# Index logits in tiles of four heads by 32 queries, summed over the heads by bursts of four 128x32 matmuls

**Trace summary.** The page is one execution under the profiler, slowest core; times in us unless marked ns, Lnnn a source line. Parts: engine busy times, 40 slices in busy tenths (PEclk is TensorE's granted clock), DMA queues, the critical chain, the costliest instruction groups (busy, mean ns, idle before and its releaser), DMA issues.

```text
span 2155.9 us, 52879 instructions; the slowest of 8 cores (2146.5 to 2155.9 us)
## 1 busy us (share of the span) xinstructions
PE 1934.3 (90%) x17956; PEld 1259.1 (58%) x17956; DVE 1206.9 (56%) x2337; ACT 1237.3 (57%) x2700; POOL 222.8 (10%) x217
## 2 busy tenths in 40 slices
PE   0058989999999999999999989899999999989999
PEld 0035444748575756657584758567667668644444
DVE  5575112364756757575757675656666545655343
ACT  0127225688887877777777765767755665631000
POOL 0010202100101010101001001010111011420000
PEclk9979998999999999999999999999999999999999
DMA  9986323211213122222112123343443223684554
GB/s 286 326 248 204 101 74 84 61 35 43 55 27 75 26 52 47 51 50 48 41 36 50 37 57 71 103 109 90 118 110 87 53 60 81 158 239 131 156 154 142
DMA packets 255410, 214.13 MB, mean 99 GB/s; under 512 B 27441, under 2 KB 220337, under 8 KB 253105
## 3 DMA queue, kind: packets, MB, share of 16 engines
q1 hardware_dynamic: 241330, 189.77, 33.4%
q10 hardware_dynamic: 13824, 20.98, 2.6%
HBM read 185.55 MB, written 25.17 MB: 98 GB/s over the span
## 4 chain that ended last, share of the span: by engine, by line
PE 76%; DVE 7%; issue 6%; ACT 4%; DMA 4%; SPq 2%; DVEq 0%; ACTq 0%; POOL 0%; POOLq 0%
PE ps L1199 19%; PE ps L1203 16%; PE ps L1180 10%; PE ps L1250 5%; PE ps L1271 5%; PE ps L1260 5%; PE ps L1219 5%; PE ps L1123 5%; DMA hT<-w_ada 3%; PE ps L1227 2%; ACT P L746 2%; PE ps L1209 1%; DVE RP L860 1%; DVE P L1016 1%; DVE hT L895 1%
## 5 line engine op out<-in xcount | busy, mean ns | idle before, releaser
L746 ACT ACTIVATE P<-ps,small 128x128 bf16<-128x128 f32 (+2 forms) x1088 | 465.7, 484 | 210.3 <-PE ps L1219 127.8
L1203 PE MATMUL ps<-hT,W 128*128 128x512 bf16 x2048 | 518.6, 383 | 25.6 <-DVE RP L970 17.7
L1199 PE MATMUL ps<-W,hT 128*128 128x128 bf16 x8192 | 531.6, 219 | 0.1
L1199 PEld LDWEIGHTS ps<-W,hT 128*128 128x128 bf16 x8192 | 482.4, 98 | 25.2 <-issue 4.3
L790 ACT ACTIVATE M<-ps 128x512 bf16<-128x512 f32 (+3 forms) x640 | 337.2, 543 | 120.2 <-PE ps L1260 102.6
L606 POOL CAST W<-stg 128x1024 bf16<-128x1024 f32 (+1 forms) x150 | 176.3, 1201 | 1521.2 <-PE ps L1199 692.9
L1203 PEld LDWEIGHTS ps<-hT,W 128*128 128x128 bf16 x2048 | 192.0, 98 | 221.0 <-issue 40.4
L1016 DVE TENSOR_TENSOR P<-P,mask 128x512 bf16<-128x512 bf16 (+1 forms) x320 | 209.8, 664 | 171.9 <-ACT P L746 170.4
L1048 DVE TENSOR_SCALAR_CACHE_REDUCE M<-RI,small 128x384 uint8<-128x384 f32 (+7 forms) x196 | 282.3, 1472 | 0.1
L1250 PE MATMUL ps<-RP,P 128*128 128x129 bf16 x2176 | 228.9, 220 | 24.7 <-DVE P L1016 12.5
L1250 PEld LDWEIGHTS ps<-RP,P 128*128 128x128 bf16 x2176 | 165.5, 98 | 113.6 <-issue 37.8
(11 more groups left out here) (125 smaller groups left out, 1956.8 us busy)
## 6 DMA issues: line engine op xcount, KB each, us to landing
stg<-w_in SPq DMA_DIRECT2D x144, 512.0 KB, 6.2
hT<-w_ada SPq DMA_DIRECT2D x32, 1024.0 KB, 23.2
M<-w_ada SPq DMA_DIRECT2D x64, 256.0 KB, 2.8
bmT<-x SPq DMA_DIRECT2D x42, 256.0 KB, 3.6
out<-sd ACTq DMA_DIRECT2D x42, 256.0 KB, 3.8
RI<-x SPq DMA_DIRECT2D x10, 1024.0 KB, 19.0
stg<-w_out SPq DMA_DIRECT2D x16, 512.0 KB, 7.0
M<-w_out SPq DMA_DIRECT2D x16, 512.0 KB, 7.9
```

The source lines that it names most:

```text
L746: ins = e.activation(out=Pt[k % 4][:, lo:hi], in_=PS[n % 3][:, lo:hi], func=AF.Exp, bias=biasc[:, bcol:bcol + 1], scale=1.0)
L1199: ins = e.matmul(out=bank[:, qh * 128:(qh + 1) * 128], lhsT=hT[:, dh, tb * 128:(tb + 1) * 128], rhs=W[r][:, dh, :], start=(dh == 0), stop= ...
L1203: ins = e.matmul(out=bank, lhsT=W[r][:, dh, :], rhs=hT[:, dh, i * 512:(i + 1) * 512], start=(dh == 0), stop=(dh == 15))
```

**Old kernel.**

| | before |
|---|---|
| time, median of 3 runs (us) | 2154.25 (2154.21 to 2158.45) |
| span of the profiled execution (us) | 2155.9 (cores 2146.5 to 2155.9) |
| PE busy | 1934.3 us, 90% |
| PE weight loads busy | 1259.1 us, 58% |
| VectorE busy | 1206.9 us, 56% |
| ScalarE busy | 1237.3 us, 57% |
| GpSimd busy | 222.8 us, 10% |
| chain that ended last, by engine | PE 76%, DVE 7%, issue 6%, ACT 4%, DMA 4% |
| PE idle until, 340 to 1230 us, largest | DVE line 970: 14.6 us; ACT line 790 via line 1271: 2.6 us |

**Computes.**

```python
logits = einsum('bqhd,bsd->bqhs', qic, k_idx) * IDX_DIM ** -0.5
score = einsum('bqh,bqhs->bqs', wc, relu(logits)) * IDX_HEADS ** -0.5
score = where(causal, score, NEG_INF)
_, sel = top_k(score, 256)          # k, v, softmax and PV follow on the selected keys
```

**Change tried.** The index queries are stored so that one 128-row tile holds four heads by 32 queries, not one head by 128 queries. A logit matmul has the same size as before. The sum over heads of one chunk is now four bursts, and each burst is four matmuls with 128x32 stationaries, whose outputs go to partitions 0 to 31, 32 to 63, 64 to 95 and 96 to 127 of the bank. A burst comes after the second logit tile behind its own four, and increments one semaphore. The evicted tiles have eight buffers in place of three.

```diff
 def index_scores(p):
+    late = []
     for tb in (p, 15 - p):
         for ch, (c0, cw) in enumerate(chunks(128 * (tb + 1))):
-            cost = 0.06 + cw / 2400.0
-            yield cost, ("L", tb, ch, 0)
-            yield cost, ("L", tb, ch, 1)
-            for h in range(16):
-                if h < 14:
-                    yield cost, ("L", tb, ch, h + 2)
-                yield cost, ("A", tb, ch, h)
+            for n in range(16):
+                yield 0.06 + cw / 2400.0, ("L", tb, ch, n)
+                if late and n % 4 == 1:
+                    yield late.pop()
+                if n % 4 == 3:
+                    late.append((0.3 + cw / 2400.0, ("A", tb, ch, n // 4)))
+        yield late.pop()
...
-    rts = [M[:, 512 * i:512 * (i + 1)] for i in range(3)]
+    rts = [M[:, 512 * i:512 * (i + 1)] for i in range(3)] + [RI[:, 15872 + 512 * i:15872 + 512 * (i + 1)] for i in range(5)]
...
 # TensorE, L
-    e.matmul(out=bank[:, 0:cw], lhsT=qi[slot][:, h // 2, :], rhs=(kiT, kiT_hi)[h % 2][:, ch * 512:ch * 512 + cw],
+    hg, g = divmod(h, 4)
+    col = 512 * (hg // 2) + 128 * g
+    e.matmul(out=bank[:, 0:cw], lhsT=qi[slot][:, col:col + 128], rhs=(kiT, kiT_hi)[hg % 2][:, ch * 512:ch * 512 + cw],
              start=True, stop=True).then_inc(*t_ring.up(n))
 # TensorE, A
-    e.wait_ge(*a_ring.at(RING[p, "L", tb, ch, h]))
-    e.matmul(out=acc[:, 0:cw], lhsT=dgs[0 if tb < 8 else 1][:, h, :], rhs=rts[nl % 3][:, 0:cw], start=(h == 0),
-             stop=(h == 15)).then_inc(*t_acc.up(nl))
+    e.wait_ge(*a_ring.at(RING[p, "L", tb, ch, 4 * hg + 3]))
+    for g in range(4):
+        ins = e.matmul(out=acc[32 * g:32 * g + 32, 0:cw], lhsT=dgs[0 if tb < 8 else 1][:, 4 * g + hg, :],
+                       rhs=rts[(nl + g) % 8][:, 0:cw], start=(hg == 0), stop=(hg == 3))
+    ins.then_inc(*t_acc.up(tb, ch, hg))
 # ScalarE, eviction of L
-    if nl >= 3:
-        e.wait_ge(*t_acc.at(nl - 3))
-    e.activation(out=rts[nl % 3][:, 0:cw], in_=PS[n % 3][:, 0:cw], func=AF.Relu)
+    if nl >= 8:
+        e.wait_ge(*t_acc.at(*BURSTS[nl // 4 - 2]))
+    e.activation(out=rts[nl % 8][:, 0:cw], in_=PS[n % 3][:, 0:cw], func=AF.Relu)
 # VectorE: the weights folded once to (4 heads x 32 queries), by 16 copies; the stationaries of a block
+    for g in range(4):
+        for hl in range(4):
+            e.tensor_copy(out=dst, in_=src)      # wtok quarter g -> wfold quarter hl
...
-    e.tensor_tensor(out=dgs[slot], in0=ident_bf.unsqueeze(1).to_broadcast([128, 16, 128]), ...)
+    e.tensor_tensor(out=dgs[slot], in0=fold.unsqueeze(1).to_broadcast([128, 16, 32]), ...)
 # ScalarE, prologue: index queries evicted in the new order, 8 stores of 512 KB in place of 32 of 128 KB
-    e.activation(out=Pt[n % 4], in_=PS[4 + n % 2], func=AF.Identity)
+    dst = qib[4 * c + tc].rearrange("p (a l q) -> p a l q", a=16, l=4)[:, :, l, :]
+    e.activation(out=dst, in_=PS[4 + n % 2].rearrange("p (a q) -> p a q", a=16), func=AF.Identity)
```

More of the change, by code:

```diff
@@ L246 @@
 CHUNKS = list(CHUNK)
+BURSTS = [(_tb, _ch, _hg) for _tb, _ch in CHUNKS for _hg in range(4)]
 BANK = {}
@@ L261, in build_nc @@
 def build_nc():
-    nc = bass.Bass("TRN2", target_bir_lowering=False)
+    nc = bass.Bass("TRN2", target_bir_lowering=False, dynamic_dma_scratch_size=8192)
     def dram(n, s, dt=F32, kind="ExternalInput"):
@@ L279, in build_nc @@
     biasc_d = dram("biasc", [128, 176])
-    cbf_d = dram("cbf", [128, 512], BF16)
+    cbf_d = dram("cbf", [128, 544], BF16)
     out_d = dram("out", [L, D], kind="ExternalOutput")
-    qi_d = dram("qi_s", [8, 128, L], BF16, kind="Internal")
+    qi_d = dram("qi_s", [16, 128, 1024], BF16, kind="Internal")
     y_d = dram("y_s", [8, 128, L], BF16, kind="Internal")
@@ L287, in build_nc @@
     wada_v = wada_d.rearrange("(kh kl) n -> kl kh n", kl=128)
-    qi_v = qi_d.rearrange("a p t -> p a t")
     y_v = y_d.rearrange("a p t -> p a t")
@@ L308, in build_nc @@
         sd = sds[0]
-        cbf = sb("cbf_s", [128, 512], BF16)
+        cbf = sb("cbf_s", [128, 544], BF16)
         pow2 = sb("pow2_s", [128, 32], F32)
@@ L330, in build_nc @@
         kiT_hi = RI[:, 10752:12800]
-        qi = [RI[:, 12800 + 1024 * i:12800 + 1024 * (i + 1)].rearrange("p (a t) -> p a t", a=8) for i in range(2)]
-        dgs = [RI[:, 14848 + 2048 * i:14848 + 2048 * (i + 1)].rearrange("p (h n) -> p h n", h=16) for i in range(2)]
+        qi = [RI[:, 12800 + 1024 * i:12800 + 1024 * (i + 1)] for i in range(2)]
+        dgs = [RI[:, 14848 + 512 * i:14848 + 512 * (i + 1)].rearrange("p (h n) -> p h n", h=16) for i in range(2)]
+        wfold = RI[:, 18432:18944].bitcast(F32).rearrange("p (a h) -> p a h", a=16)
+        qib = [[P_t[:, :], M[:, 0:2048]][i % 2] for i in range(4)] + [RI[:, 2048 * i:2048 * (i + 1)] for i in range(4)]
         wtok = RI[:, 18944:19456].bitcast(F32).rearrange("p (a h) -> p a h", a=16)
@@ L369, in build_nc @@
         ctri = cbf[:, 384:512]
+        fold = cbf[:, 512:544]
         sc, Avec, Shv, bsh, bsc, g2, gq, ss, std, rstd, c2, tmp16 = (small[:, 16 * i:16 * (i + 1)] for i in range(12))
@@ L481, in load_qi @@
                 slot = 0 if tb < 8 else 1
-                e.dma_start(out=qi[slot], in_=qi_v[:, :, tb * 128:(tb + 1) * 128]).then_inc(*d_qi[slot].up(tb))
+                e.dma_start(out=qi[slot], in_=qi_d[tb, :, :]).then_inc(*d_qi[slot].up(tb))
             e.dma_start(out=c2, in_=c2_d).then_inc(*d_c.up())
@@ L507, in sp @@
                 load(n)
-            for sl in range(4):
-                e.wait_ge(*d_qs[sl].at(28 + sl))
+            for tc in range(4):
+                e.wait_ge(*d_qs[tc].at(1))
             e.wait_ge(*t_x.at(3, 15))
@@ L543, in sp @@
                 if ph == 9:
-                    e.wait_ge(*t_acc.at(639))
+                    e.wait_ge(*t_acc.at(*CHUNKS[-1], 3))
                     for tb in (7, 8):
@@ L658, in act @@
             nq = [0]
[L660 to L663, removed]
             def take_qi(p, tc):
@@ L667, in take_qi, with spill_qi @@
                 nq[0] += 1
+                c, l = divmod(p, 4)
                 e.wait_ge(*t_proj.at("qi", p, tc))
[L669 to L673, removed]
+                if c == 0 and l == 0 and tc >= 2:
+                    e.wait_ge(*d_qs[tc - 2].at(0))
+                dst = qib[4 * c + tc].rearrange("p (a l q) -> p a l q", a=16, l=4)[:, :, l, :]
+                e.activation(out=dst, in_=PS[4 + n % 2].rearrange("p (a q) -> p a q", a=16), func=AF.Identity).then_inc(*a_proj.up("qi", p, tc))
+            def spill_qi(c, tc):
+                e.wait_ge(*a_proj.at("qi", 4 * c + 3, tc))
+                e.dma_start(out=qi_d[4 * tc:4 * tc + 4, :, 512 * c:512 * c + 512].rearrange("t p n -> p t n"),
+                            in_=qib[4 * c + tc].rearrange("p (t n) -> p t n", t=4)).then_inc(*d_qs[tc].up(c))
             for tb in range(4):
@@ L692, in act @@
                     take_qi(i, G)
+                spill_qi(0, G)
             for p in range(4, 8):
@@ L695, in act @@
                     take_qi(p, tc)
-            spill_qi(31)
+                    if p == 7 and tc:
+                        spill_qi(1, tc - 1)
+            spill_qi(1, 3)
             def rsqrt(src, ndim, before, done):
@@ L740, in act @@
                         else:
-                            e.wait_ge(*d_qs[k].at(28 + k))
+                            e.wait_ge(*d_qs[0].at(0))
+                            e.wait_ge(*d_qs[2].at(0))
                         for r0 in range(0, 512, SPAN[h]):
@@ L787, in act @@
                         e.wait_ge(*t_ring.at(n))
-                        if nl >= 3:
-                            e.wait_ge(*t_acc.at(nl - 3))
-                        e.activation(out=rts[nl % 3][:, 0:cw], in_=PS[n % 3][:, 0:cw], func=AF.Relu).then_inc(*a_ring.up(n))
-                    elif s[0] == "A" and s[3] == 15:
+                        if nl >= 8:
+                            e.wait_ge(*t_acc.at(*BURSTS[nl // 4 - 2]))
+                        elif nl == 0:
+                            for tc in range(4):
+                                e.wait_ge(*d_qs[tc].at(1))
+                        e.activation(out=rts[nl % 8][:, 0:cw], in_=PS[n % 3][:, 0:cw], func=AF.Relu).then_inc(*a_ring.up(n))
+                    elif s[0] == "A" and s[3] == 3:
                         tb, ch = s[1:3]
@@ L794, in act @@
                         cw = min(512, 128 * (tb + 1) - 512 * ch)
-                        e.wait_ge(*t_acc.at(LOGIT[tb, ch, 15]))
+                        e.wait_ge(*t_acc.at(tb, ch, 3))
                         if p >= 2:
@@ L911, in dve @@
                 e.tensor_copy(out=wtok[:, tb, :], in_=PS[6 + tb % 2][:, 0:16]).then_inc(*v_proj.up("wi", tb))
+            e.wait_ge(*v_proj.at("wi", 15))
+            for g in range(4):
+                for hl in range(4):
+                    src = wtok[32 * g:32 * g + 32, :, :].rearrange("p a (c l e) -> p a c l e", c=2, l=4)[:, :, :, hl, :]
+                    dst = wfold[32 * hl:32 * hl + 32, :, 4 * g:4 * g + 4].rearrange("p a (c e) -> p a c e", c=2)
```

(22 more changed lines are left out.)

**Predicted.** The prediction took TensorE to bound the kernel where the change acts. Head sums save 117 - 29 - 24 = 64 us, 10 us are given back to waits, so 2154 - 54 = 2100 us, within 2070 to 2152 us.

**Effect.** Change in run time: -1.0%.

The changed kernel takes 2133.2 us (2131.0 to 2137.2), against 2154.2 us before: ratio 0.9898, 95% interval 0.9886 to 0.9911, so 21 us or 1.0% faster. The forecast was 2100 us, 54 us faster.

A forecast was written before the change was run, and what follows sets the result against it.

The forecast's parts named there:

- TensorE bounds the phases with index work: Where the change acts, TensorE is busy 190.31 and 191.41 us of two 200 us stretches; time taken from its queue shortens the span.
- The four 128x32 matmuls of a burst run side by side: In the head sums, matmuls on different array quarters run together, so 117 us become 29 us; 4 chances in 5.
- A burst costs 0.15 us beyond a quarter of the columns: At each of 160 head-sum bursts, 0.15 us for filling and emptying the array, 24 us in all, leaving 64 us saved.
- I give back 10 us: At the shared ring of three banks, TensorE waits more often for ScalarE, taking 10 us from the 64 us saved.
- ScalarE's average share: ScalarE's share of the 918 us of these phases rises from 79% to about 85% with 64 us gone; evictions stay 337.2 us.

**Why the prediction had the side right and the gain too large.**

The prediction was 2100 us, within 2070 to 2152; 2133.2 us was measured, 21 us saved where 54 were forecast. Two terms of its sum were too small, both to the same side, and they make up the difference. Below, a stretch is the time from the first to the last head sum on core 1, and a wait is what passes beyond a matmul's columns at the full clock (and beyond an undisturbed burst's own time) until the next one starts, where that is over 0.12 us.

- TensorE bounds the phases with index work, and time taken from its queue shortens the span: right. The stretch went from 915.0 to 891.8 us, 23 us, which is the whole gain.
- The four 128x32 matmuls of a burst run side by side, for which it gave 4 chances in 5: right. Four of 512 columns start within 0.01 us of each other, and with full-width matmuls in their place the stretch grew from 891.8 to 933.4 us. The Trainium skill, "TensorE: Matmul & The Clock Gate", in "Why this matters for your kernels", has three such matmuls at 2.38 times the speed; here four in a row would take 0.853 us, and a burst holds TensorE for 0.331 us, or 0.427 us with the way in, which is 2.0 times the speed.
- A burst costs 0.15 us beyond a quarter of the columns, 24 us in all: too little. It is 0.096 us ahead of the burst and 0.331 - 0.213 = 0.118 us in it and behind it, 0.214 us together and 34 us over the 160 bursts. So the head sums went from 117.0 to 63.1 us, and 53.9 us were saved where 64 were forecast.
- "I give back 10 us" for ScalarE: this is the step that failed. The forecast had the mechanism, a shared ring of three banks at which TensorE waits more often, and mis-sized it. The waits of TensorE grew by 32.4 us (52.2 to 84.6), 23.7 us of it until ScalarE. The forecast put the 10 us beside ScalarE's average share, which it saw rise from 79% to 85%; the 79% is the higher of its two rows, the other gives 74%. The share hardly rose (703.0 of 915.0 us before, 694.3 of 891.8 us after, 77% to 78%), and it was not what mattered: with full-width matmuls in the new order ScalarE was busy for only 75% of the stretch, and TensorE still waited 20.8 us more than before.

The main cause of the small gain: the change took away the head-sum matmuls that stood between the logit tiles, in time and in order, and TensorE then waited until ScalarE for 47.9 us in place of 24.2. Some 16 us of this growth came at the tiles that share the ring of three banks that ScalarE empties, and 7 us at the bursts, which wait for the last eviction of their four tiles. The runs split the 32.4 us of new waits on core 1; the figure in brackets is the part that is no wait but matmuls at 1.2 GHz, half the full clock, estimated from their columns:

| full evictions, waits in us | head sums one after another | side by side |
|---|---|---|
| order of the kernel before | 52.2 (1.1) | - |
| changed kernel, logit tiles evenly spaced | 62.4 (0) | 73.1 (0) |
| changed kernel as it is | 73.0 (2.2) | 84.6 (8.6) |

About 10 us come with the bursts and the rest of the new order, 9 to 11 us with the closer runs of logit tiles, and 9 to 12 us with the faster head sums. The lower figures hold for core 3: there the granted clock of the changed kernel did not fall to half in the middle of the stretch, as it did four times on core 1 after waits of 1.9 to 2.4 us, and the waits are 81.6 us and the stretch 888.8 us. With the logit tiles spaced evenly the clock stayed full on every core. The forecast had no term for this; it is worth an estimated 3 us of the stretch on core 1.

The closer runs are pure scheduling: with the logit tiles spaced evenly, by the weights of the merge alone, the kernel took 2117.6 us. That they cost through ScalarE is shown by cutting its evictions to 128 columns: this took 25.2 us off the stretch of the changed kernel and 8.4 us off the kernel before, and the even spacing, worth 9.9 to 12.9 us with full evictions, was then worth 3.5 us. With the evictions cut, the waits of the changed kernel still exceed those of the kernel before by 15.3 us, so about half of the 32.4 us hang on the evictions' length. What the forecast had in hand was the count: an order in which 289 of the 959 tiles of the ring in phases 1 to 7 follow another with no projection step or head sum between became one with 508.

With both the even spacing and the evictions of 128 columns, 43.5 of the 53.9 us arrive in the stretch. The last 10 us were not traced to one cause by a run.

**What to carry to other kernels.**

When matmuls that separated the users of a small ring of banks become faster or are bunched, count how closely the ring's users now follow each other; an average share of the emptying engine does not tell of it. In a merged order the weights decide this: here a bunch that carried its own cost pushed its neighbours together, and the cost spread over the tiles it serves spaced them evenly, which was worth 16 us of the kernel's time. Charge a switch to narrow matmuls at both ends, and use it only where the columns pay for it. Before waits are added up, look whether the granted clock was the same in both kernels.

**What the runs showed of the hardware.**

A burst of four 128x32 matmuls costs, with its way in, 0.427 us at 512 columns and 0.267 us at 128 columns. Four full-width matmuls in a row need 0.853 and 0.213 us for their columns, so at 128 columns the side-by-side form loses 0.05 us. The fixed part stands on either side: in the burst at 899.94 us the weight loads start only 0.31 us after the matmul ahead, whose columns need 0.213 us, while the full-width loads behind it overlap the running matmuls. The Trainium skill, "TensorEngine Tiling (Array Packing)", "Key Properties", says that changing the tiling mode drains TensorE; the trace agrees, with 0.096 us ahead of a burst and 0.118 us in it and behind it.

The matmuls of the bursts, line 1291, core 1 (count: shortest, median and longest ns, first and last start, forms):

```profile
L1291 PE MATMUL ps<-RI x400: 216/389/391, 331.4 to 1223.2; 128*32 128x512 bf16 x94, 128*32 128x128 bf16 x15, 128*32 128x384 bf16 x13, 128*32 128x256 bf16 x12
L1291 PE MATMUL ps<-M,RI x240: 229/389/391, 331.4 to 1220.7; 128*32 128x512 bf16 x84, 128*32 128x128 bf16 x12, 128*32 128x256 bf16 x12, 128*32 128x384 bf16 x12
```

A matmul of a burst lasts 389 ns in the middle, where one of before lasted 379 ns: four streams at once cost the single one next to nothing.
